# Stick-breaking prompt values with the values as weights, and the output turned back

**Profile.** One profiled execution on the slowest core, in us unless ns is written; L12 is line 12 of the kernel. 1 busy time (PEld: TensorE's weight loads), 2 busy tenths in 40 slices (PEclk: granted clock), 3 DMA queues, 4 the chain that ended last, 5 costly groups with the idle time before them and its releaser, 6 DMA issues. The chain is left out here.

```text
span 2950.0 us, 50400 instructions
## 1 busy us (share of the span) xinstructions
PE 2669.5 (90%) x21040; PEld 2038.8 (69%) x21040; DVE 1594.3 (54%) x2127; ACT 891.8 (30%) x1537; POOL 263.5 (9%) x516
## 2 busy tenths in 40 slices
PE   6988999999999899689969899999999988996998
PEld 5766777767666676568757667777676666765787
DVE  5634445545376676554356344455353766666553
ACT  3122223222354444311031222232223544443211
POOL 0011111111010011000000011111110100110000
PEclk9999999999999999789979899999999998998999
DMA  4377887867512111443244778878675121113442
GB/s 154 139 284 279 304 309 266 276 225 266 173 44 62 48 44 44 147 143 128 93 153 148 277 281 308 297 269 277 221 278 161 44 66 44 43 44 147 153 140 79
DMA packets 230842, 505.85 MB, mean 171 GB/s; under 512 B 39904, under 2 KB 110688, under 8 KB 214240
## 3 DMA queue, kind: packets, MB, share of 16 engines
q0 software_dynamic: 53248, 268.45, 25.0%
q1 hardware_dynamic: 177376, 234.28, 23.9%
HBM read 427.14 MB, written 75.50 MB: 170 GB/s over the span
## 5 line engine op out<-in xcount | busy, mean ns | idle before, releaser
L552 PE MATMUL A_acc<-A_w_hi,A_ht_hi 128*128 128x512 f32 x1728 | 728.2, 421 | 51.5 <-DVE A_w_lo L908 31.7
L552 PE MATMUL A_acc<-A_w_hi,A_ht_lo 128*128 128x512 f32 x1728 | 687.1, 398 | 0.0
L552 PE MATMUL A_acc<-A_w_lo,A_ht_hi 128*128 128x512 f32 x1728 | 686.3, 397 | 0.0
L552 PEld LDWEIGHTS A_acc<-A_w_hi,A_ht_hi 128*128 128x128 f32 x1728 | 332.2, 192 | 142.6 <-DVE A_w_lo L908 36.2
L552 PEld LDWEIGHTS A_acc<-A_w_hi,A_ht_lo 128*128 128x128 f32 x1728 | 331.3, 192 | 74.8
L552 PEld LDWEIGHTS A_acc<-A_w_lo,A_ht_hi 128*128 128x128 f32 x1728 | 333.2, 193 | 56.2
L923 DVE STREAM_TRANSPOSE A_kt<-A_kt 128x2048 f32<-128x2048 f32 x128 | 294.0, 2304 | 106.8 <-DMA A_kt<-in_cache_da_k 71.4
L518 PEld LDWEIGHTS A_ov<-A_kt,A_probs 128*128 128x128 f32 x1728 | 215.7, 201 | 69.8 <-issue 51.3
L518 PE MATMUL A_ov<-A_kt,A_probs 128*128 128x64 f32 (+1 forms) x1728 | 235.8, 290 | 10.1 <-issue 5.5
L497 PE MATMUL A_csc<-A_kt 64*128 64x512 f32 (+3 forms) x768 | 212.2, 542 | 25.6 <-ACT A_v L659 25.6
L908 DVE TENSOR_TENSOR A_w_lo<-A_w_raw,A_w_hi 128x1024 fp32r<-128x1024 f32 x96 | 115.9, 1214 | 169.1 <-ACT A_w_hi L697 168.8
(11 more groups left out here) (138 smaller groups left out, 3466.0 us busy)
## 6 DMA issues: line engine op xcount, KB each, us to landing
A_kt<-in_cache_da_k POOLq DMA_DIRECT2D x64, 1024.0 KB, 11.0
A_v<-in_cache_da_v POOLq DMA_DIRECT2D x64, 1024.0 KB, 5.9
A_kt<-in_cache_sb_k POOLq DMA_DIRECT2D x64, 1024.0 KB, 12.3
A_v<-in_cache_sb_v POOLq DMA_DIRECT2D x64, 1024.0 KB, 6.3
A_w_raw<-in_w_in SPq DMA_DIRECT2D x96, 512.0 KB, 5.3
tmp_gates<-A_stage SPq DMA_DIRECT2D x72, 256.0 KB, 2.0
D_gate<-tmp_gates SPq DMA_DIRECT2D x72, 256.0 KB, 3.6
D_w_raw<-in_w_merge SPq DMA_DIRECT2D x32, 512.0 KB, 6.0
```

The lines of the kernel that those rows point to most:

```text
L552: last = nc.tensor.matmul(acc[:, acc_bank(n), :], h[:, k, rows], w[:, slot, cols], start=(k == 0 and j == 0), stop=(k == KC - 1 and j == 2))
```

**Timings so far.**

| | before |
|---|---|
| time, median of 3 | 2951.37 us (2948.59 to 2952.73) |
| time of the profiled execution | 2951.81 us |
| its span | 2950.0 us |
| TensorE matmul busy | 2669.5 us (90%) |
| TensorE weight load busy | 2038.8 us (69%) |
| VectorE busy | 1594.3 us (54%) |
| ScalarE busy | 891.8 us (30%) |
| mean DMA rate | 171 GB/s |

**Reference program.**

```python
def sb_attn_block(q, k, v, q_pos, k_pos):
    z = jnp.einsum('bqhd,bkhd->bhqk', q, k).astype(jnp.float32) * (HEAD_DIM ** -0.5)
    mask = k_pos[None, :] < q_pos[:, None]
    log_fail = jnp.where(mask, jax.nn.log_sigmoid(-z), 0.0)
    after = lax.cumsum(log_fail, axis=3, reverse=True) - log_fail
    a = jnp.where(mask, jnp.exp(jax.nn.log_sigmoid(z) + after), 0.0)
    return jnp.einsum('bhqk,bkhd->bqhd', a.astype(v.dtype), v)
...
    u = h @ w_in                       # (1152 rows x 1024) @ (1024 x 6144) in a layer
...
        o_sb = sweep_self(sb_attn_block, qs, ks, vs, q_pos)      # prompt: blocks of 128 queries
```

**Change tried.** For the stick-breaking items the values product takes the values (64 columns of a head) as weights and moves the turned attention weights (128 queries) past them, so that the output comes out turned, one head in each half of the partitions. VectorE copies it to SBUF (take_o), TensorE turns it back by a transpose (turn_o, placed after the next item's prob_t), and VectorE copies that to the staging tile (out). Two more product tiles a layer are dealt out in the prompt, the sample items stand closer, and the small statistics tile of the samples is doubled.

```diff
@@ -116,7 +116,12 @@
 
     def values(n):
         add("values", n)
-        add("out", n)
+        add("out" if n < NP_T else "take_o", n)
+
+    def turn_o(n):
+        if n >= NP_T:
+            add("turn_o", n)
+            add("out", n)
 
     merged(slice_in(0))
     for m in range(2):
@@ -133,14 +138,16 @@
         if n:
             values(n - 1)
         merged([(rounds, "prob_t", n, u, j) for u in range(1 if n < NP_T else 2) for j in range((n % NP_T + 4) // 4)])
+        turn_o(n - 1)
     values(ITEMS - 1)
+    turn_o(ITEMS - 1)
     return steps, r
 
 
-TILES_ALONE = 92
+TILES_ALONE = 90
 FILL = {("scores", 0, 0): 1, ("scores", 1, 0): 2, ("slice_t", 1, 0, 0): 1, ("scores", 8, 0): 1,
         ("prob_t", 9, 1, 0): 1, ("prob_t", 10, 1, 0): 1, ("prob_t", 11, 1, 0): 1, ("prob_t", 12, 1, 0): 2,
-        ("prob_t", 13, 1, 0): 2, ("prob_t", 14, 1, 0): 2, ("prob_t", 15, 0, 0): 1, ("values", 15): 1}
+        ("prob_t", 13, 1, 0): 2, ("prob_t", 14, 1, 0): 3, ("prob_t", 15, 0, 0): 1, ("prob_t", 15, 1, 0): 1, ("values", 15): 1}
 
 
 def mix_plan():
@@ -150,8 +157,8 @@
     def at(pos, *token):
         plan.append((pos, len(plan), token))
 
-    starts = [17.9 + 3.87 * s for s in range(DEC_BATCH)]
-    starts += [starts[-1] + 3.87 + 5.25 * s for s in range(DEC_BATCH)]
+    starts = [17.9 + 3.83 * s for s in range(DEC_BATCH)]
+    starts += [starts[-1] + 3.83 + 5.0 * s for s in range(DEC_BATCH)]
     for n in range(NBLK * NT):
         for p in range(WP):
             at(n + p / WP, "mm", n, p)
@@ -256,7 +263,7 @@
                  "vn_in", "pv_done", "osc_ready", "sel_done", "c_o_ready", "co_stored",
                  "p_surv_set", "p_turned", "p_f_a", "p_f_v", "p_raw_ready", "p_masked", "p_qk_done", "p_max_ready", "p_s_free",
                  "p_weights_ready", "p_pv_done", "p_o_ready", "p_dve_step", "p_nat_q", "p_nat_k", "p_nat_v0", "p_nat_v1",
-                 "p_ost0", "p_ost1", "p_ost2", "p_ost3"]
+                 "p_ost0", "p_ost1", "p_ost2", "p_ost3", "p_o_taken", "p_o_turned"]
         S = {n: scope.enter_context(nc.semaphore(f"A{l}_{n}")) for n in names}
         stored, free = [S["st0"], S["st1"]], [S["free0"], S["free1"]]
         ht_hi = sbuf("A_ht_hi", [P, KC, NT * P], F32R)
@@ -280,7 +287,7 @@
         z_new = sbuf("A_z_new", [P, DEC_SEQ])
         stats = [sbuf(f"B_stats{p}", [P, 8]) for p in range(2)]
         small = sbuf("A_small", [P, 8])
-        cstats = sbuf("A_cstats", [P, 8])
+        cstats_of = [sbuf(f"A_cstats{p}_", [P, 8]) for p in range(2)]
 
         x_in = fail[:, 0:2 * D_MODEL].rearrange("p (t c) -> p t c", t=2)
         hn, nw = probs[:, 0:D_MODEL], probs[:, D_MODEL:2 * D_MODEL]
@@ -303,6 +310,7 @@
         surv = by_map(fail[:, 0:2 * SEQ])
         wt = by_map(probs[:, 0:2 * SEQ])
         o_st = v_own[:, :].rearrange("p (s c) -> p s c", s=4)
+        o_tr = osc[:, :]
 
         acc = psum("A_acc", [P, 2, BLK])
         csc = psum("A_csc", [P, NPIECE, BLK])
@@ -512,12 +520,21 @@
                         past(pe, "p_o_ready", (h - 1) * ITEMS + n)
                         if qb == 0:
                             pe.wait_ge(p_v_sems[a], h * 16)
-                        for u in range(a + 1):
-                            cols = slice(0, P) if a == 0 else slice(u * HD, (u + 1) * HD)
-                            for j in range(qb + 1):
-                                last = nc.tensor.matmul(ov[:, cols], wt[:, u, j * P:(j + 1) * P], nat_v[a][:, j, cols],
+                        for j in range(qb + 1):
+                            if a == 0:
+                                last = nc.tensor.matmul(ov[:, 0:P], wt[:, 0, j * P:(j + 1) * P], nat_v[0][:, j, :],
                                                         start=(j == 0), stop=(j == qb))
+                            else:
+                                for u in range(2):
+                                    cols = slice(u * HD, (u + 1) * HD)
+                                    last = nc.tensor.matmul(ov[cols, 0:P], nat_v[1][:, j, cols], wt[:, u, j * P:(j + 1) * P],
+                                                            start=(j == 0), stop=(j == qb))
                         last.then_inc(S["p_pv_done"], 1)
+                    elif kind == "turn_o":
+                        n = step[1]
+                        pe.wait_ge(S["p_o_taken"], (h - 1) * NP_T + (n - NP_T + 1))
+                        past(pe, "p_o_ready", (h - 1) * ITEMS + n)
+                        nc.tensor.transpose(ov[:, P:2 * P], o_tr, ident[:, :]).then_inc(S["p_o_turned"], 1)
 
                 pe.wait_ge(const["loaded"], 16 * const["n_loads"])
                 for token in PLAN:
@@ -715,6 +732,7 @@
                         act.wait_ge(S["c_qk"], n + 1)
                         old, new = slice(0, PAST_LEN), slice(PAST_LEN, KEYS)
                         bank = by_bank(csc[:, :, :])
+                        cstats = cstats_of[n % 2]
                         if n < DEC_BATCH:
                             act.wait_ge(S["c_max"], n + 1)
                             act.wait_ge(S["round_free"], ROUND["new_scores", n] + 1)
@@ -839,6 +857,11 @@
                                 step_(nc.vector.tensor_tensor_scan(out_, in_, in_, 1.0, ALU.mult, ALU.bypass))
                                 nc.vector.tensor_tensor(e[:, u, 0:keys], surv[:, u, SEQ - keys:SEQ], e[:, u, 0:keys], ALU.mult)\
                                     .then_inc(S["p_weights_ready"], 1)
+                    elif kind == "take_o":
+                        n = step[1]
+                        dve.wait_ge(S["p_pv_done"], (h - 1) * ITEMS + (n + 1))
+                        past(dve, "p_o_turned", (h - 1) * NP_T + (n - NP_T))
+                        nc.vector.tensor_copy(o_tr, ov[:, 0:P]).then_inc(S["p_o_taken"], 1)
                     elif kind == "out":
                         n = step[1]
                         dve.wait_ge(S["p_pv_done"], (h - 1) * ITEMS + (n + 1))
@@ -847,7 +870,8 @@
                         if n < NP_T:
                             ins = nc.vector.tensor_scalar(o_st[:, n % 4, :], ov[:, 0:P], stats[n % 2][:, 4:5], None, ALU.mult)
                         else:
-                            ins = nc.vector.tensor_copy(o_st[:, n % 4, :], ov[:, 0:P])
+                            dve.wait_ge(S["p_o_turned"], (h - 1) * NP_T + (n - NP_T + 1))
+                            ins = nc.vector.tensor_copy(o_st[:, n % 4, :], ov[:, P:2 * P])
                         ins.then_inc(S["p_o_ready"], 1)
 
                 step = Steps(dve, S["dve_step"])
```

**Predicted.** The prediction took TensorE to bound both the sample stage and the prompt; -58 us for values passes, +19 for turns and +6 for VectorE's copies gave -33 us, so 2918 us, 8 times in 10 between 2886 and 2943.

**Effect.** The edit cost 1.1% of the run time.

The changed kernel takes 2983.17 us (median of 4 runs, 2978.39 to 2988.04) where the kernel before, run beside it, takes 2952.05 us: a ratio of 1.0111, 95% interval 1.0097 to 1.0126. It is slower by about 31 us. The profiled execution took 2987.22 us with a span of 2985.5 us.

The account below looks back on a forecast made before the run.

Parts of the forecast that it names:

- A values pass falls from 115 to about 65 ns: Stick-breaking values product in the prompt: 65 ns estimated for two column groups, 1152 passes, about 58 us of TensorE time saved.
- The rival of two column halves that do not overlap: Values product: passes cost as much or 20 ns more, turns and copies on top; about 2985 us; slower given 0.07.
- A turn costs 0.3 us of TensorE: Transposing the values output back: about 0.15 us, 0.3 us with the wait for its copy; 64 turns, 19 us added.
- TensorE bounds the prompt, so 58 us of its time are 58 us of the kernel's: Prompt: TensorE, busy 88.91 of 100 us in the second head, sets the time, so 58 us saved there count fully.
- the 39 us that the sum gave for product and turns: Prompt, TensorE's part of the sum: -58 us for the values passes and +19 us for the turns.
- read as slack: Second prompt head: VectorE, busy 71.71 of 100 us, has spare time, so 18 us of added copies cost only 6 us.
- The moved tiles are the same work in either place, and the sample stage gets shorter by what the prompt takes back: Two product tiles a layer, sample stage to prompt: equal work in either place, closer sample items follow; no term in the sum.

**Why the prediction was wrong.**

The prediction was 2918 us, with a range of 2886 to 2943; measured were 2983.17 us.

The main cause of the slowdown is the placing of the two product tiles of the input projection that each layer moved from the sample stage into the prompt, together with the closer sample items, and not the new values product. Moved alone, with the old values product, they made the kernel 2976.27 us instead of 2950.53; the values product alone gave 2949.71 us, as before. Two faults of placing carry most of the loss, and each was taken away by itself; a third shows in the traces alone:

- *A tile's end inside a run of quarters.* A product tile is computed in four quarters, which are dealt out among the prompt's steps. With 18 quarters in each of the four prompt heads (slices of 128 columns), heads 2 and 4 begin in mid tile; four times a layer TensorE has to start a tile while ScalarE has not emptied the only bank. These waits are 10.6 us in the first layer's prompt, and behind one of 3.06 us TensorE's passes followed at 0.43 instead of 0.23 us; the granted clock of the differential part of head 2, where it lies, was 0.84 instead of 0.91. Half of the waits also hold a load of ScalarE's function table, 8 loads more in the two layers; every run that took the waits away took these away too. With whole tiles in every head the kernel took 2955.02 us, 28 us less than the change.
- *ScalarE's order in the sample stage.* Sample items exactly 5.0 tiles apart put every stick-breaking item's sigmoids behind the copy of an unfinished tile, the scan ended late, and TensorE waited for the weights, 5.7 us in all from 400 to 790 us of the span, where the kernel before had no such wait. With the sigmoids one place earlier the kernel took 2966.10 us, 17 us less than the change.
- *Weight work that moved along.* With two tiles fewer ahead of the prompt, the splitting of weights by ScalarE and VectorE that belongs to the next tiles falls among the stick-breaking items of head 1, ahead of a copy that the next item needs. In the first layer this copy started at 856.30 us, though what it copies was done at 853.46. The stick-breaking part of head 1 took 69.9 us in both layers of the change instead of 65.6; it was 69.4 to 71.5 us in every run with the moved tiles, and 65.6 us with the values product alone. No run took this away by itself, so its share of the 31 us is read from the traces and not shown by an experiment.

With the first two taken away the kernel took 2939.11 us, 0.3% less than the kernel before; they add up, so they are separate losses.

Point by point:

- *A values pass falls from 115 to about 65 ns.* Right: 62 ns, 1.97 us for 32. The Trainium skill, "TensorEngine Tiling (Array Packing)", section Performance Considerations, names this swap of the stationary and the streaming operand with two column tiles for a width of 64, and its section Overview gives up to 2x for that width; the trace agrees with 1.87x (3.68 to 1.97 us). The rival of two column halves that do not overlap did not occur; that its time of about 2985 us is close to the measured one is chance.
- *A turn costs 0.3 us of TensorE.* Right, and on the high side: the 32 turns of the first layer take 6.2 us from start to next start without the waits behind them, and TensorE waited 1.6 us for the copies ahead of them, some 0.24 us a turn together.
- *TensorE bounds the prompt, so 58 us of its time are 58 us of the kernel's.* Wrong. With the values product alone TensorE was busy for 35.9 us less, near the 39 us that the sum gave for product and turns, and the kernel was no faster. In the longer stick-breaking items the loop through VectorE's scans, ScalarE's sigmoids and copies and TensorE's last turns sets the pace, and the values product is not in it. Its saved time became waits: with the values product alone TensorE stood idle for 11.2 instead of 5.8 us in the stick-breaking part of head 1, which took 65.6 us both times, at a granted clock of 1.00 both times. That VectorE was busy for only 72 of 100 us was read as slack, but this loop alternates between engines and leaves each of them idle in turn: VectorE waited 3.00 us at one copy in it with either product. In the other heads the clock may have taken a part as well (0.93 instead of 0.95 over the first prompt). The Trainium skill, "TensorEngine Tiling (Array Packing)", section Performance Considerations, says that tiling makes the product faster and not the emptying of PSUM; here the added copy lengthened an item of that loop by 0.2 us (10.54 instead of 10.34).
- *The moved tiles are the same work in either place, and the sample stage gets shorter by what the prompt takes back.* Wrong, and the step that turned the sign. The sample stage gave back nothing (773.2 to 775.8 us in the first layer, with 11 us of passes less), and the prompt became 16 us longer. With the sigmoids moved and whole tiles in every head, the sample stage did give back 8 and 10 us in the two layers. The prediction looked at amounts of work and not at where, in each engine's fixed order, a tile ends, what stands behind its copy and which weight work comes with it.

Not settled: what the 8 table loads cost apart from the waits for the bank, what the weight work in head 1 costs by itself, why the values product and the moved tiles together cost some 6 us more than the sum of each alone, and why the sample stage with the sigmoids ahead alone is only 5 to 7 us shorter than before.

**What to carry to other kernels.**

Work that is dealt out as filler has boundaries: where a filler tile ends, its bank has to be emptied before the next one starts, so count the quarters through all repetitions and keep each tile's end at the end of a run, with other work behind it. When the spacing of items changes, look again at the order in which each engine meets the neighbours; a copy that waits for an unfinished tile holds up all that stands behind it in its engine's order. When tiles move, look which other work, such as the preparing of their weights, moves with them into a loop that has no room for it. And a busy share of 89% does not show that an engine sets the pace: follow one item's loop in the timeline, and see whether the work to be shortened is in it.

**What the runs showed of the hardware.**

- Two products of 64 weight columns in the two column halves of the array, each of 128 moving float32 columns, followed at 62 ns a pass, while four of 32 columns followed at 34 ns (1.08 us for 32).
- A wait of TensorE of 3.06 us was followed by passes at half the clock, 0.43 us apart instead of 0.23 us. The whole part of head 2 lost 6.8 us, of which the wait itself is not half. The same part before had a granted clock of 0.91, so it held a slow stretch without such a wait too; after, it is 0.84.
- A change between the exponentials and the sigmoid on ScalarE costs one table load of 1.28 us; the next instruction starts 0.02 us behind it (912.58 to 912.60 us). The Trainium skill, "ScalarE: Activation LUTs", section What ACT_TABLE_LOAD costs, has the same 1283 ns, with a drain of about 1380 ns beside it; the timeline shows no such gap ahead of the load (911.29 to 911.30 us) or behind it. Tiles that end among the exponentials added 8 loads in the two layers (36 instead of 28); what these cost apart from the waits for the bank was not parted: with two quarters shifted, both went together, and the kernel took 2957.98 us.
